# Attention inner loop: items of two key blocks instead of four, four PSUM slots instead of two, scores issued two items ahead

## The chip, the cores and the metric

The kernel runs on all 8 cores of one Trainium2 chip. The cores do not talk to each other: each takes one batch element and every second query block of 128 tokens of it. The metric is device time in microseconds (us) of the slowest core, for one execution of the whole layer.

## The reference

The layer has two branches. One is differential attention (8 heads, each with two score maps of key size 64 and a value size of 128), the other gated linear attention in chunks. Both outputs are normalised, gated, projected, merged, projected again and normalised. The change touches the attention alone:

```
def probs(q, k):
    s = einsum("bhqd,bhkd->bhqk", q, k) * 64 ** -0.5
    return softmax(where(k_pos <= q_pos, s, -inf))
p = probs(q1, k1) - lam * probs(q2, k2)
o = einsum("bhqk,bhkv->bhqv", p, v)          # then rms_norm(o), per head
```

There are 16 learned meta tokens ahead of 4096 real ones, in 4 batch elements, with a model width of 1024.

## The kernel before

The program is one straight list of instructions per engine. A helper, `S.op(engine, function, reads, writes)`, appends an instruction to its engine's list and puts the waits that its operands need in front of it. Every engine works off its own list in order, so the order in which the Python code emits operations sets the order on each engine. PSUM banks and SBUF tiles are tracked by a key each (`ps0` to `ps7`, `Pt00`, ...), whole banks and whole tiles.

Each core holds 34 key blocks: block 0 has the 16 meta tokens, blocks 1 to 17 the "other" tokens (those of the partner core, the first or last padded), blocks 18 to 33 its "own". For query block i (0 to 15) the kernel uses the meta block, i+1 other blocks and i+1 own blocks, and the last own block needs the causal mask.

The attention runs over four pairs of heads (`hp`). For each pair a first part projects K and V for all key blocks (lines 688 to 709, helper `rope` and `transposes`). A second part then runs over `items`. An item is one query block i, one head h of the pair, and a group of up to four key blocks. Groups are made separately from the meta block, the other list and the own list, so that a head of query block i has the meta item, ceil((i+1)/4) items of other blocks and as many of own blocks. i is the outer loop, h the inner one. Here "boundary" means the change from one head's last item to the next head's meta item; there are 32 for a pair of heads and 128 in all, and at half of them i changes too.

For an item:

- `emit_st` (line 747) puts one score matmul for each key block on TensorE (line 753, 256 columns: both score maps side by side). Two blocks fill one PSUM bank. Item n uses banks 0 and 1 if n is even, 2 and 3 if it is odd.
- `emit_exp_pv` (line 757) puts one exponential for each bank on ScalarE (line 769), for the item that ends in the causal block one multiplication with the triangle on GpSimd (line 775), and then two value matmuls for each key block on TensorE (line 784, 129 columns, the last of which sums the weights), accumulated in bank 4 or 5. At the first item of a head, a matmul of zeros (line 762) opens the accumulation.
- `finalize` (line 789), after the last item of a head: two reciprocals and two combinations on VectorE (lines 790, 792, 794, 797), then a square with its sum on ScalarE (line 800), and after the second head the logarithm and exponential of the norm (lines 804, 806) and the scaled outputs on VectorE (line 810).

The order around these is in lines 814 to 831: the scores of item n+1 are emitted before the exponentials and value matmuls of item n. At the first item of a query block, `q_proj(i + 1)` (line 714; eight matmuls at line 717, then `rope` on VectorE and GpSimd) is emitted ahead of that; and right before the scores of the next query block's first item, `q_tr` (line 722) emits two transposes on TensorE (line 724) and two copies on VectorE (lines 727, 730), for which those scores wait. The query operand lies in `QTz[i % 2]`.

After the four pairs come the gates, the two branch projections with their merge, and the output projection, all unchanged. The functions are printed below.

Of the kernel before, what the change touches and what calls it, by code (L numbers as in the profile page):

```python
# [9 lines left out]
AF = mybir.ActivationFunctionType  # L10
# [191 lines left out]
def build(S, debug=False, stop=None):  # L202
    nc = S.nc
# [48 lines left out]
    tri = sbuf(None, "tris", [128, 128], F32)  # L252
# [9 lines left out]
    PS = [None] * 8  # L262
# [6 lines left out]
    def pk(i, part="a"):  # L269
        return f"ps{i}"  # L270
# [4 lines left out]
    def ld(dst, src, key, q="sp"):  # L275
# [16 lines left out]
         reads=["lamt0"], writes=["lams0"])  # L292
    S.op("dve", lambda: nc.vector.reduce_sum(out=lams[:, 1:2], in_=lamt[:, 64:128], axis=AX.X),
         reads=["lamt1"], writes=["lams1"])
    S.op("act", lambda: nc.scalar.activation(out=lams[:, 2:4], in_=lams[:, 0:2], func=AF.Exp),
         reads=["lams0", "lams1"], writes=["lams23"])
# [9 lines left out]
    t = 16  # L306
# [4 lines left out]
    for ci, (t0, n) in enumerate(chunks):  # L311
        b = ci % 2
        S.dma("sp", lambda b=b, t0=t0, n=n: nc.sync.dma_start(out=xs[b][:, :, 0:n], in_=D["xT"][:, :, t0:t0 + n]),
              writes=[f"xs{b}"])
        S.op("act", lambda b=b, n=n: nc.scalar.activation(out=sq[b][:, :, 0:n], in_=xs[b][:, :, 0:n], func=AF.Square),
             reads=[f"xs{b}"], writes=[f"sq{b}"])
        for c in range(8):
            S.op("pe", lambda b=b, n=n, c=c: nc.tensor.matmul(PS[b][:, 0:n], lhsT=ones_bf[:, :], rhs=sq[b][:, c, 0:n],
                                                             start=(c == 0), stop=(c == 7)),
                 reads=[f"sq{b}", "ones_bf"], writes=[pk(b)])  # L320
        S.op("act", lambda b=b, n=n: nc.scalar.activation(out=rb[b][:, 0:n], in_=PS[b][:, 0:n], func=AF.Ln,
                                                          bias=EPS, scale=1.0 / 1024.0),
             reads=[pk(b)], writes=[f"rb{b}"])
        S.op("act", lambda b=b, n=n: nc.scalar.activation(out=rb[b][:, 0:n], in_=rb[b][:, 0:n], func=AF.Exp, scale=-0.5),
             reads=[f"rb{b}"], writes=[f"rb{b}"])
        for c in range(8):
            S.op("dve", lambda b=b, n=n, c=c, t0=t0: nc.vector.scalar_tensor_tensor(
                out=uT[:, c, t0:t0 + n], in0=xs[b][:, c, 0:n], scalar=normw[:, c:c + 1], in1=rb[b][:, 0:n],
# [21 lines left out]
    for c in range(8):  # L350
# [33 lines left out]
         writes=["smask"])  # L384
# [121 lines left out]
    for h in range(4):  # L506
# [3 lines left out]
         reads=["dec_pre1", "fcol"], writes=["a1"])  # L510
    for h in range(4):
        bank = 1 + (h // 2)
# [4 lines left out]
            reads=["kh_pre1", "v_pre1"], writes=[pk(bank, "ab"[h % 2])])  # L517
        S.op("dve", lambda h=h: nc.vector.tensor_scalar(out=junk[:], in0=Sst[:, h, :], scalar1=a1[:, h:h + 1],
                                                        scalar2=None, op0=ALU.mult),
             reads=[f"S{h}", "a1"], writes=["junk"])  # L520
        S.op("dve", lambda h=h, bank=bank, cs_=cs_: nc.vector.scalar_tensor_tensor(
            out=Sst[:, h, :], in0=PS[bank][:, cs_], scalar=fcol[:, 0:1], in1=junk[:], op0=ALU.mult, op1=ALU.add),
            reads=[pk(bank, "ab"[h % 2]), "junk", "fcol"], writes=[f"S{h}"])
# [158 lines left out]
    for hp in range(4):  # L682
# [31 lines left out]
        def q_proj(i):  # L714
            t0q = OWN0 + i * 128
            for c in range(8):
                S.op("pe", lambda c=c: nc.tensor.matmul(PS[6][:, 0:256], lhsT=uT[:, c, t0q:t0q + 128],
                                                        rhs=wq[:, c, :], start=(c == 0), stop=(c == 7)),
                     reads=["uT", wqk], writes=[pk(6)])
            return rope(6, 1 + NOTH + i, 128)  # L720
# [14 lines left out]
        for i in range(NOWN):  # L735
            qblk = 1 + NOTH + i
            for h in range(2):
                groups = [[(0, 0, 16)]]
                oth = [(1 + j, OTH0 + j * 128, 128) for j in range(i + 1)]
                own = [(1 + NOTH + j, OWN0 + j * 128, 128) for j in range(i + 1)]  # L740
                for lst in (oth, own):
                    for a in range(0, len(lst), 4):
                        groups.append(lst[a:a + 4])
                for gi, grp in enumerate(groups):
                    items.append(dict(i=i, h=h, grp=grp, first=(gi == 0), last=(gi == len(groups) - 1), qblk=qblk))

        def emit_st(it, r):
            i, h, grp = it["i"], it["h"], it["grp"]
            qt = QTz[i % 2]
            for s_, (kb, kt0, kbs) in enumerate(grp):  # L750
                bank = 2 * r + s_ // 2
                c0 = (s_ % 2) * 256
                S.op("pe", lambda bank=bank, c0=c0, kt0=kt0, kbs=kbs: nc.tensor.matmul(  # L753
                    PS[bank][0:kbs, c0:c0 + 256], lhsT=KT[:, h, kt0:kt0 + kbs], rhs=qt[:, h, :], start=True, stop=True),
                    reads=[f"KT{kb}", f"QT{i % 2}"], writes=[pk(bank)])

        def emit_exp_pv(it, r, ob):
            i, h, grp, qblk = it["i"], it["h"], it["grp"], it["qblk"]
            bs = grp[0][2]
            ncol = len(grp) * 128 if bs == 128 else 128  # L760
            if it["first"]:
                S.op("pe", lambda: nc.tensor.matmul(PS[4 + ob][:, 0:258], lhsT=zeros_bf[:, :],
                                                    rhs=Vaug[:, 1, :, :].rearrange("p a b -> p (a b)")[:, 0:258],
                                                    start=True, stop=False, skip_group_check=True),
                     reads=["zeros_bf", "Vones"], writes=[pk(4 + ob)])
            nbk = (len(grp) + 1) // 2
            for bi in range(nbk):
                nk = min(2, len(grp) - 2 * bi)
                S.op("act", lambda bi=bi, nk=nk: nc.scalar.activation(  # L769
                    out=Pt[bi][r][0:bs, 0:nk * 256], in_=PS[2 * r + bi][0:bs, 0:nk * 256], func=AF.Exp, scale=0.125),  # L770
                    reads=[pk(2 * r + bi)], writes=[f"Pt{bi}{r}"])
            if grp[-1][0] == qblk:
                s_ = len(grp) - 1
                bi, c0 = s_ // 2, (s_ % 2) * 256
                S.op("pool", lambda bi=bi, c0=c0: nc.gpsimd.tensor_tensor(  # L775
                    out=Pt[bi][r][:, c0:c0 + 256].rearrange("p (b t) -> p b t", t=128),
                    in0=Pt[bi][r][:, c0:c0 + 256].rearrange("p (b t) -> p b t", t=128),
                    in1=tri[:].unsqueeze(1).to_broadcast([128, 2, 128]), op=ALU.mult),
                    reads=[f"Pt{bi}{r}", "tri"], writes=[f"Pt{bi}{r}"])
            for s_, (kb, kt0, kbs) in enumerate(grp):  # L780
                bi, c0 = s_ // 2, (s_ % 2) * 256
                for b in range(2):
                    lastmm = it["last"] and s_ == len(grp) - 1 and b == 1
                    S.op("pe", lambda b=b, bi=bi, c0=c0, kb=kb, kbs=kbs, lastmm=lastmm: nc.tensor.matmul(  # L784
                        PS[4 + ob][:, b * 129:(b + 1) * 129], lhsT=Pt[bi][r][0:kbs, c0 + b * 128:c0 + (b + 1) * 128],
                        rhs=Vaug[0:kbs, kb, h, 0:129], start=False, stop=lastmm, skip_group_check=True),
                        reads=[f"Pt{bi}{r}", f"V{kb}", "Vones"], writes=[pk(4 + ob)])

        def finalize(i, h, ob):
            S.op("dve", lambda: nc.vector.reciprocal(rl[:, 0:1], PS[4 + ob][:, 128:129]),  # L790
# [12 lines left out]
            if h == 1:  # L803
# [4 lines left out]
                for h2 in range(2):  # L808
# [2 lines left out]
                        out=o_a[:, i, hh * 128:(hh + 1) * 128], in0=o2[:, h2, :], scalar=ssa[:, 2 + h2:3 + h2], in1=sw8[:],  # L811
                        op0=ALU.mult, op1=ALU.mult), reads=[f"o2{h2}", "ssar", "sw8"], writes=[f"o_a{i}"])

        qr = q_proj(0)
        q_tr(0, qr)
        emit_st(items[0], 0)
        qr_next = None
        for n_, it in enumerate(items):
            r = n_ % 2
            i, h = it["i"], it["h"]  # L820
            ob = (2 * i + h) % 2
            if it["first"] and h == 0 and i + 1 < NOWN:
                qr_next = q_proj(i + 1)
            if n_ + 1 < len(items):
                nx = items[n_ + 1]
                if nx["first"] and nx["h"] == 0:
                    q_tr(nx["i"], qr_next)
                emit_st(nx, (n_ + 1) % 2)
            emit_exp_pv(it, r, ob)
            if it["last"]:  # L830
                finalize(i, h, ob)
# [204 lines left out]
```

How the kernel before makes its waits and increments, by code:

```python
    def _wait_tok(self, e, tok):  # L54
        if tok[0] == "eng":
            _, pe_, ps_ = tok
            if self.rec:
                self.need.add((pe_, ps_))
                return
            val = self.sigmap[(pe_, ps_)]
            if self.waited[e].get(pe_, 0) >= val:
                return
            self.waited[e][pe_] = val
            self.eng(e).wait_ge(self.esems[pe_], val)
        else:
            _, q, idx, val = tok
            if self.rec:
                return
            key = (q, idx)
            if self.dma_waited[e].get(key, 0) >= val:
                return
            self.dma_waited[e][key] = val
            self.eng(e).wait_ge(self.dsems[q][idx], val)
# [37 lines left out]
    def op(self, e, fn, reads=(), writes=()):  # L111
        self.ninstr += 1
        for t in self._deps(e, reads, writes):
            self._wait_tok(e, t)
        s = self.seq[e]
        self.seq[e] += 1
        tok = ("eng", e, s)
        if not self.rec:
            ins = fn()
            if (e, s) in self.need_in:
                ins.then_inc(self.esems[e], 1)
                self.sigcount[e] += 1
                self.sigmap[(e, s)] = self.sigcount[e]
        self._commit(tok, reads, writes)
        return tok
# [1 line left out]
    def dma(self, q, fn, reads=(), writes=()):  # L127
# [10 lines left out]
        tok = ("dma", q, idx, val)  # L138
        if not self.rec:
            fn().then_inc(self.dsems[q][idx], 16)
        self._commit(tok, reads, writes)
```

## Time and profile before

| | |
|---|---|
| runs shown | 2884.14 and 2996.18 us, their middle 2940.16 us |
| profiled execution | 2886.14 us, span of its slowest core 2885.1 us |
| spans of the eight cores | 2869.2 to 2885.1 us |
| busy, share of the span | TensorE matmuls 68%, weight loads 42%, VectorE 25%, ScalarE 36%, GpSimd 20% |

The shares are means over stages with different limits. The attention lies between about 873 and 2253 us of the span, in four like stretches (one for each pair of heads) with the K and V projections between them. Weight loads overlap matmuls. In the rows further down, a time in square brackets is how long the engine had been idle before the row's first instruction, and the name behind the arrow is what released it. The profile's clock column is the clock that TensorE was granted, 1.00 for 2.4 GHz and 0.5 for 1.2 GHz.

### The profile page before, as it was taken

The numbers are of one execution on the slowest core, as the hardware profiler recorded it, in microseconds if no ns is written. First come the engines' busy times: TensorE is split into PE (matmuls) and PEld (weight loads), VectorE is DVE, ScalarE is ACT, GpSimd is POOL, SyncE is SP. The second block draws the span as 40 slices with busy tenths as digits, with TensorE's granted clock in tenths as the row PEclk, the third lists the DMA queues.
The fourth block names the chain that finished last, engine by engine and source line by source line (L and its number), as shares of the span: only waits on it lengthen the run. The fifth ranks groups of instructions, "written<-read, shape, count | busy, mean of one in ns | idle before, by whom it ended". The sixth has DMA issues, their size and how long they took to land.

```text
span 2885.1 us, 44337 instructions; the slowest of 8 cores (2869.2 to 2885.1 us)
## 1 busy us (share of the span) xinstructions
PE 1973.7 (68%) x13896; PEld 1218.6 (42%) x13896; DVE 724.9 (25%) x1797; ACT 1030.2 (36%) x2439; POOL 574.2 (20%) x1457
## 2 busy tenths in 40 slices
PE   2217584858396777967779677796777897777464
PEld 1103231313174555835568455674556453333221
DVE  4503324242332211322113221132211231111022
ACT  3302232323113566235662356623566331111011
POOL 0021112020262110621106211053110111222100
PEclk9997685858596999968999689896899998899776
DMA  4440000000111000010000100000000333333233
GB/s 121 124 61 1 1 1 1 1 1 1 17 23 16 1 2 2 9 15 1 1 1 9 16 1 1 1 2 1 1 2 2 26 34 30 30 30 30 44 117 110
DMA packets 93219, 63.72 MB, mean 22 GB/s; under 512 B 54192, under 2 KB 86464, under 8 KB 92992
## 3 DMA queue, kind: packets, MB, share of 16 engines
q0 software_dynamic: 68224, 25.25, 8.5%
q1 hardware_dynamic: 24768, 35.63, 3.9%
q8 instruction: 119, 1.95, 0.3%
q14 instruction: 108, 0.88, 0.1%
HBM read 77.73 MB, written 8.39 MB: 30 GB/s over the span
## 4 chain that ended last, share of the span: by engine, by line
PE 50%; DVE 13%; issue 11%; ACT 11%; DMA 8%; POOL 5%; DVEq 1%; ACTq 1%; SPq 0%; POOLq 0%
PE ps L784 10%; PE ps L896 8%; PE ps L753 8%; ACT arena L769 5%; PE ps L407 4%; PE ps L693 4%; PE ps L698 4%; PE ps L856 4%; DMA arena<-xo 2%; DMA arena<-w_in 2%; DVE arena L794 2%; DMA arena<-xT 2%; POOL arena L775 2%; DVE arena L797 1%; DMA arena<-w_ba 1%
## 5 line engine op out<-in xcount | busy, mean ns | idle before, releaser
L784 PE MATMUL ps<-arena 128*128 128x129 bf16 (+1 forms) x4608 | 489.2, 239 | 252.5 <-ACT arena L769 175.5
L769 ACT ACTIVATE arena<-ps 128x512 bf16<-128x512 f32 (+2 forms) x1280 | 606.2, 547 | 117.5 <-PE ps L753 115.0
L784 PEld LDWEIGHTS ps<-arena 128*128 128x128 bf16 (+1 forms) x4608 | 346.3, 106 | 398.6 <-issue 351.0
L753 PE MATMUL ps<-arena 128*128 128x256 bf16 (+1 forms) x2304 | 436.6, 305 | 60.5 <-DVE arena L730 60.5
L896 PE MATMUL ps<-arena 128*128 128x512 bf16 x1024 | 238.9, 398 | 66.4 <-DMA arena<-w_ba 66.4
L753 PEld LDWEIGHTS ps<-arena 128*128 128x128 bf16 (+1 forms) x2304 | 219.4, 107 | 121.3 <-issue 81.8
L775 POOL TENSOR_TENSOR arena<-arena 128x256 bf16<-128x256 bf16 x128 | 85.9, 671 | 690.8 <-ACT arena L769 690.8
L896 PEld LDWEIGHTS ps<-arena 128*128 128x128 bf16 x1024 | 103.5, 102 | 201.5 <-issue 92.3
L800 ACT ACTIVATE arena<-arena 128x128 f32<-128x128 f32 x128 | 39.6, 309 | 387.4 <-DVE arena L797 387.4
L693 PE MATMUL ps<-arena 128*128 128x256 bf16 (+1 forms) x1088 | 143.3, 275 | 17.8 <-DMA arena<-w_in 17.8
L652 POOL CAST arena<-arena 128x256 bf16<-128x256 f32 (+1 forms) x200 | 79.2, 396 | 365.9 <-DVE arena L650 313.7
L698 PE MATMUL ps<-arena 128*128 128x256 bf16 (+1 forms) x1088 | 143.3, 275 | 2.0 <-DMA arena<-w_in 2.0
L925 PE MATMUL ps<-arena 128*128 128x512 bf16 x256 | 85.9, 512 | 84.9 <-DVE arena L928 45.5
L701 ACT CAST arena<-ps 128x256 bf16<-128x256 f32 (+1 forms) x136 | 50.6, 372 | 243.0 <-PE ps L698 241.3
L790 DVE RECIPROCAL arena<-ps 128x1 f32<-128x1 f32 x128 | 21.6, 168 | 452.0 <-PE ps L784 447.2
L856 PE MATMUL ps<-arena 128*128 128x512 bf16 x512 | 122.6, 383 | 9.8 <-DMA arena<-w_in 9.8
L900 ACT ACTIVATE arena<-ps 128x512 f32<-128x512 f32 x64 | 38.1, 597 | 250.6 <-PE ps L896 217.8
L407 PE MATMUL ps<-arena 128*128 128x512 bf16 (+1 forms) x544 | 123.6, 389 | 0.0
L650 DVE COPY arena<-ps 128x256 f32<-128x256 f32 (+1 forms) x200 | 84.3, 422 | 133.1 <-PE ps L693 67.4
L698 PEld LDWEIGHTS ps<-arena 128*128 128x128 bf16 (+1 forms) x1088 | 107.2, 99 | 16.1 <-issue 2.4
L693 PEld LDWEIGHTS ps<-arena 128*128 128x128 bf16 (+1 forms) x1088 | 97.9, 98 | 31.6 <-issue 19.2
L727 DVE COPY arena<-ps 64x256 bf16<-64x256 bf16 x64 | 18.1, 283 | 368.6 <-PE ps L724 368.6
(126 smaller groups left out, 2292.4 us busy)
## 6 DMA issues: line engine op xcount, KB each, us to landing
arena<-xT SPq DMA_DIRECT2D x16, 1024.0 KB, 5.7
arena<-w_in POOLq DMA_DIRECT2D x40, 256.0 KB, 5.2
arena<-xo SPq DMA_DIRECT2D x16, 512.0 KB, 4.0
out<-arena SPq DMA_DIRECT2D x16, 512.0 KB, 2.9
arena<-w_in POOLq DMA_DIRECT2D x12, 512.0 KB, 9.8
arena<-w_in POOLq DMA_DIRECT2D x16, 128.0 KB, 4.1
arena<-w_ba POOLq DMA_DIRECT2D x8, 256.0 KB, 4.7
arena<-w_bb POOLq DMA_DIRECT2D x8, 256.0 KB, 5.6
```

What stands on the lines that cost most here:

```text
L407: S.op("pe", lambda c=c, j=j, half=half, bank=bank: nc.tensor.matmul(PS[bank][0:bs, :], lhsT=uT[:, c, t0 + j * bs:t0 + (j + 1) * bs], rhs= ...
L650: S.op("dve", lambda: nc.vector.tensor_copy(kf[r][0:bs, :], PS[src_bank][0:bs, 0:256]), reads=[pk(src_bank)], writes=[f"kf{r}"])
L652: S.op("pool", lambda: nc.gpsimd.tensor_copy(kbb[r][0:bs, :], kf[r][0:bs, :]), reads=[f"kf{r}"], writes=[f"kbb{r}"])
L693: S.op("pe", lambda c=c, t0=t0, bs=bs, kbank=kbank: nc.tensor.matmul(PS[kbank][0:bs, 0:256], lhsT=uT[:, c, t0:t0 + bs], rhs=wk_sb[:, c, :] ...
L698: S.op("pe", lambda c=c, t0=t0, bs=bs, vbank=vbank: nc.tensor.matmul(PS[vbank][0:bs, 0:256], lhsT=uT[:, c, t0:t0 + bs], rhs=wv_sb[:, c, :] ...
L753: S.op("pe", lambda bank=bank, c0=c0, kt0=kt0, kbs=kbs: nc.tensor.matmul(PS[bank][0:kbs, c0:c0 + 256], lhsT=KT[:, h, kt0:kt0 + kbs], rhs=q ...
L769: S.op("act", lambda bi=bi, nk=nk: nc.scalar.activation(out=Pt[bi][r][0:bs, 0:nk * 256], in_=PS[2 * r + bi][0:bs, 0:nk * 256], func=AF.Exp ...
L775: S.op("pool", lambda bi=bi, c0=c0: nc.gpsimd.tensor_tensor(out=Pt[bi][r][:, c0:c0 + 256].rearrange("p (b t) -> p b t", t=128), in0=Pt[bi] ...
L784: S.op("pe", lambda b=b, bi=bi, c0=c0, kb=kb, kbs=kbs, lastmm=lastmm: nc.tensor.matmul(PS[4 + ob][:, b * 129:(b + 1) * 129], lhsT=Pt[bi][r ...
L856: S.op("pe", lambda k=k, wb=wb, ts_=ts_, g=g: nc.tensor.matmul(PS[g][:, :], lhsT=wz[wb][:, k, :], rhs=uT[:, k, ts_], start=(k == 0), stop= ...
L896: S.op("pe", lambda n_=n_, k=k, src=src, sl=sl, wb=wb, ph4=ph4: nc.tensor.matmul(PS[ph4 + n_][:, :], lhsT=wc[n_][wb][:, k, :], rhs=src[:, ...
L925: S.op("pe", lambda k=k, i=i, half=half, bank=bank: nc.tensor.matmul(PS[bank][:, :], lhsT=mT[:, k, i * 128:(i + 1) * 128], rhs=wout_sb[:, ...
```

## The change

Groups are made of two key blocks at most instead of four. Each item then needs one PSUM bank; item n uses bank n mod 4, and the probability tile `Pt[r // 2][r % 2]` with r = n mod 4 (the same four tiles as before). One exponential serves an item. The scores of items 0 and 1 are emitted ahead of the loop, and in the loop the scores of item n+2 are emitted before the exponential and value matmuls of item n. `q_tr` moves with them: it is emitted ahead of the scores of the next query block's first item, now at the last but one item of the query block. `finalize` and `q_proj` keep their places.

```
-                    for a in range(0, len(lst), 4):
-                        groups.append(lst[a:a + 4])
+                    for a in range(0, len(lst), 2):
+                        groups.append(lst[a:a + 2])
...
-                bank = 2 * r + s_ // 2
+                bank = r
...
-            nbk = (len(grp) + 1) // 2
-            for bi in range(nbk):
-                nk = min(2, len(grp) - 2 * bi)
-                S.op("act", lambda bi=bi, nk=nk: nc.scalar.activation(
-                    out=Pt[bi][r][0:bs, 0:nk * 256], in_=PS[2 * r + bi][0:bs, 0:nk * 256], func=AF.Exp, scale=0.125),
-                    reads=[pk(2 * r + bi)], writes=[f"Pt{bi}{r}"])
+            nk = len(grp)
+            ptile = Pt[r // 2][r % 2]
+            pkey = f"Pt{r}"
+            S.op("act", lambda: nc.scalar.activation(
+                out=ptile[0:bs, 0:nk * 256], in_=PS[r][0:bs, 0:nk * 256], func=AF.Exp, scale=0.125),
+                reads=[pk(r)], writes=[pkey])
...
+        LA = 2
         qr = q_proj(0)
         q_tr(0, qr)
-        emit_st(items[0], 0)
+        for n0 in range(LA):
+            emit_st(items[n0], n0 % 4)
         qr_next = None
         for n_, it in enumerate(items):
-            r = n_ % 2
+            r = n_ % 4
...
-            if n_ + 1 < len(items):
-                nx = items[n_ + 1]
+            if n_ + LA < len(items):
+                nx = items[n_ + LA]
                 if nx["first"] and nx["h"] == 0:
                     q_tr(nx["i"], qr_next)
-                emit_st(nx, (n_ + 1) % 2)
+                emit_st(nx, (n_ + LA) % 4)
             emit_exp_pv(it, r, ob)
```

The triangle multiplication and the value matmuls read `ptile` in the same way as they read `Pt[bi][r]` before; their number and shapes do not change.

## Rows read from the trace of the kernel before

**Rows 1.** Spans of the cores, with the mean granted TensorE clock.

```profile
core 0: 2885.1 us, clock 0.843
```

**Rows 2.** Busy time by stretch, core 0; columns named in the first line; the first pair of heads.

```profile
core 0: us, PE busy (x) PEld busy (x) DVE busy (x) ACT busy (x) POOL busy (x), PEclk, DMA share, GB/s
873.00:1163.00 290.00, 213.18 (x1927) 157.29 (x1926) 56.25 (x203) 167.97 (x414) 43.34 (x108) 0.85 0.03 4
```

**Rows 3.** The same view, start of the first pair (query blocks 0 to 3).

```profile
872.00:925.00 53.00, 35.40 (x215) 21.88 (x215) 15.14 (x54) 19.27 (x60) 10.83 (x28) 0.61 0.15 17
```

**Rows 4.** Waits over all four attention stretches: who waited for whom, us, times, longest us.

```profile
ACT arena L800 <- DVE arena L797: 387.4, 128, 4.0
PE ps L784 <- ACT arena L769: 175.5, 130, 2.3
ACT arena L769 <- PE ps L753: 115.0, 169, 7.2
PE ps L784 <- POOL arena L775: 61.1, 68, 2.3
PE ps L753 <- DVE arena L730: 60.5, 64, 1.3
```

**Rows 5.** Waits of ScalarE in the first pair, its start left out.

```profile
ACT arena L769 <- PE ps L753: 20.2, 40, 0.9
```

**Rows 6.** Timeline of ScalarE, from several heads: start us, duration us, operation, count, idle before.

```profile
881.27 0.38 ACT L769 ACTIVATE arena<-ps 128x256 bf16<-128x256 f32 x1 [0.73 <-PE ps L753]
...
1008.49 2.58 ACT L769 ACTIVATE arena<-ps 128x512 bf16<-128x512 f32 x5 [0.41 <-PE ps L753]
...
1065.89 3.59 ACT L769 ACTIVATE arena<-ps 16x256 bf16<-16x256 f32 x8
1070.10 3.35 ACT L769 ACTIVATE arena<-ps 128x512 bf16<-128x512 f32 x7 [0.62 <-PE ps L753]
...
2241.62 8.29 ACT L769 ACTIVATE arena<-ps 16x256 bf16<-16x256 f32 x17
```

**Rows 7.** Timeline at a boundary inside one query block (i = 12, first to second head).

```profile
1073.59 0.67 POOL L775 TENSOR_TENSOR arena<-arena 128x256 bf16<-128x256 bf16 x1 [4.61 <-ACT arena L769]
...
1074.41 0.27 PE L784 MATMUL ps<-arena 128*128 128x129 bf16 x2 [0.50 <-POOL arena L775]
...
1076.89 0.37 PE L784 MATMUL ps<-arena 16*128 16x129 bf16 x2 [1.57 <-ACT arena L769]
```

**Rows 8.** Timeline at a boundary where the query block changes (i = 11 to 12).

```profile
1061.54 0.28 PE L724 MATMUL ps<-arena 128*128 128x128 bf16 x2
...
1062.29 0.67 POOL L775 TENSOR_TENSOR arena<-arena 128x256 bf16<-128x256 bf16 x1 [10.09 <-ACT arena L769]
...
1062.75 0.27 PE L753 MATMUL ps<-arena 128*16 128x256 bf16 x1 [0.94 <-DVE arena L730]
1062.95 0.63 PE L784 MATMUL ps<-arena 128*128 128x129 bf16 x8
...
1063.69 0.17 DVE L790 RECIPROCAL arena<-ps 128x1 f32<-128x1 f32 x1 [1.08 <-PE ps L784]
```

**Rows 9.** Timeline of TensorE, two full groups in a row at full clock.

```profile
1059.99 0.62 PE L784 MATMUL ps<-arena 128*128 128x129 bf16 x8
...
1060.88 0.82 PE L784 MATMUL ps<-arena 128*128 128x129 bf16 x8
```

**Rows 10.** Timeline after a boundary, TensorE at half clock: two groups and ScalarE.

```profile
1078.03 1.07 PE L784 MATMUL ps<-arena 128*128 128x129 bf16 x8
...
1079.68 1.52 ACT L769 ACTIVATE arena<-ps 128x512 bf16<-128x512 f32 x3 [0.64 <-PE ps L753]
1079.74 0.81 PE L784 MATMUL ps<-arena 128*128 128x129 bf16 x8
```

**Rows 11.** Timeline of a short head (i = 1, first head).

```profile
888.53 0.67 POOL L775 TENSOR_TENSOR arena<-arena 128x256 bf16<-128x256 bf16 x1
889.35 0.59 PE L784 MATMUL ps<-arena 128*128 128x129 bf16 x4 [2.29 <-POOL arena L775]
```

More of the change, by code:

```diff
@@ L765, in emit_exp_pv @@
                      reads=["zeros_bf", "Vones"], writes=[pk(4 + ob)])
-            nbk = (len(grp) + 1) // 2
-            for bi in range(nbk):
-                nk = min(2, len(grp) - 2 * bi)
-                S.op("act", lambda bi=bi, nk=nk: nc.scalar.activation(
-                    out=Pt[bi][r][0:bs, 0:nk * 256], in_=PS[2 * r + bi][0:bs, 0:nk * 256], func=AF.Exp, scale=0.125),
-                    reads=[pk(2 * r + bi)], writes=[f"Pt{bi}{r}"])
-            if grp[-1][0] == qblk:
[L773 to L777, printed above, removed]
+            nk = len(grp)
@@ new lines, in emit_exp_pv @@
+            ptile = Pt[r // 2][r % 2]
[3 more added lines that the diff above has]
+                reads=[pk(r)], writes=[pkey])
+            if grp[-1][0] == qblk:
+                c0 = (len(grp) - 1) * 256
+                S.op("pool", lambda c0=c0: nc.gpsimd.tensor_tensor(
+                    out=ptile[:, c0:c0 + 256].rearrange("p (b t) -> p b t", t=128),
+                    in0=ptile[:, c0:c0 + 256].rearrange("p (b t) -> p b t", t=128),
@@ L778, in emit_exp_pv @@
                     in1=tri[:].unsqueeze(1).to_broadcast([128, 2, 128]), op=ALU.mult),
-                    reads=[f"Pt{bi}{r}", "tri"], writes=[f"Pt{bi}{r}"])
+                    reads=[pkey, "tri"], writes=[pkey])
             for s_, (kb, kt0, kbs) in enumerate(grp):
-                bi, c0 = s_ // 2, (s_ % 2) * 256
+                c0 = s_ * 256
                 for b in range(2):
                     lastmm = it["last"] and s_ == len(grp) - 1 and b == 1
-                    S.op("pe", lambda b=b, bi=bi, c0=c0, kb=kb, kbs=kbs, lastmm=lastmm: nc.tensor.matmul(
-                        PS[4 + ob][:, b * 129:(b + 1) * 129], lhsT=Pt[bi][r][0:kbs, c0 + b * 128:c0 + (b + 1) * 128],
+                    S.op("pe", lambda b=b, c0=c0, kb=kb, kbs=kbs, lastmm=lastmm: nc.tensor.matmul(
+                        PS[4 + ob][:, b * 129:(b + 1) * 129], lhsT=ptile[0:kbs, c0 + b * 128:c0 + (b + 1) * 128],
@@ L786, in emit_exp_pv @@
                         rhs=Vaug[0:kbs, kb, h, 0:129], start=False, stop=lastmm, skip_group_check=True),
-                        reads=[f"Pt{bi}{r}", f"V{kb}", "Vones"], writes=[pk(4 + ob)])
+                        reads=[pkey, f"V{kb}", "Vones"], writes=[pk(4 + ob)])
         def finalize(i, h, ob):
```

## The prediction, made before the changed kernel was run

> **What bounds the kernel now.** The spans first [rows 1]: the slowest core needs 2885.1 us at a mean granted clock of 0.843, and the others are within 16 us, so I argue on core 0. The profiled execution took 2886.14 us, 1.04 us more than its span. The middle of the two runs shown, 2940.16, is 54 above it (they lie 112 apart), so my sum is made against 2886.
>
> Then busy time by stretch. One pair of heads takes 290 us, in which TensorE is busy 213 and ScalarE 168 [rows 2]; four pairs make about 1160 us, the stage that the change touches. Neither engine is full, so I turn to the waits [rows 4]. The three large ones are ScalarE's: 387.4 us at 128 places where the square of line 800 waits for VectorE's line 797; TensorE's 175.5 us at line 784, for exponentials; and 115.0 us where exponentials (line 769) wait for scores (line 753).
>
> The timeline says which engine is the chain. In the last head of a pair, 17 exponentials (meta and 16 of two blocks) run in 8.29 us without a gap [rows 6], 0.49 each, or 0.98 for four blocks. TensorE at full clock goes from one group's value matmuls to the next's in 1060.88 - 1059.99 = 0.89 us [rows 9]. So with the clock at 1.00 ScalarE is the bound and TensorE follows closely. At half clock the same step takes 1079.74 - 1078.03 = 1.71 us [rows 10]: there TensorE is the bound, and ScalarE waits 0.64 in each group. At a boundary all is latency: last exponential, triangle (0.67), last value matmuls, four VectorE steps, square, exponential of the next meta item. TensorE sits idle there for 0.50 and then 1.57 us [rows 7]. A head's time is therefore ScalarE's busy time, plus the boundary (387.4 / 128 = 3.0 us), plus its waits for scores. I count on ScalarE's chain.
>
> **What lookahead can't touch.** The square of line 800 stands in ScalarE's queue ahead of the next head's exponentials, before and after, because `finalize` is emitted right after the head's last item. However early the next head's scores are ready, no exponential of it runs until VectorE has finished. The largest wait, 387.4 us, stays, and with it TensorE's idle time at boundaries. Numbers and shapes of all instructions stay too: a list of m blocks gave ceil(m/2) exponentials and still does, and matmuls, triangles and DMAs are the same. No queue gets an instruction more, and waits on semaphores stay at one for each bank and tile. These edits I cost at nothing; ScalarE's busy time is the cover of TensorE's part of them.
>
> **How deep the lookahead is.** In blocks it hardly grows. Before, when a full group's value matmuls start, four more blocks have been scored, so eight are in flight. After, items n, n+1 and n+2 are in flight: six blocks, in three of the four slots, as item n+3 is emitted only after item n's value matmuls. For full groups nothing is won. TensorE must bring scores of two blocks within 0.98 us of the end of exponential n, and needs roughly 0.1 to start, 0.22 for four value matmuls, 0.22 for two score matmuls (quarters of 0.89) and 0.2 until they are seen, 0.75 in all: it fits.
>
> What is won is at **short groups**. Where a list leaves one block over (lists of 5, 9, 13), the next item has one short exponential, and the scores after it come too late: 0.62 us of idle time. Two over (6, 10, 14) cost 0.41 [rows 6]. With items of two, two more exponentials are always covered. For a pair that is 6 heads x 0.62 = 3.7 and 6 x 0.41 = 2.5. Heads with lists of 1 to 4 blocks show gaps up to 0.73 [rows 6]; I take six gaps of 0.5, 3.0. Not all of it reaches the end: in the first head of an early query block the triangle waits for GpSimd, which is busy with `rope` of the next queries, and TensorE idles 2.29 us for it [rows 11]; 0.8 of the 3.0 I strike out. So 8.4 us a pair, **33.6 us** in all. Bounds: nothing (if the late scores have another cause), and all of it with the struck part, 37.
>
> The rest is what the half clock makes. A pair's waits for scores without its start are 20.2 us [rows 5]; less 9.2 leaves 11, about 44 for four pairs. There TensorE is behind by its own work (1.71 against 0.98), and an order that does the same work in other slices brings no block earlier. At the restart after a boundary four blocks have been scored ahead in both versions. I take 0; bounds 0 and 44.
>
> **What is moved.** `q_tr` comes one item earlier, with its transposes and VectorE copies, and TensorE stands 0.94 us for these copies [rows 8], 60.5 us in 64 places [rows 4]. Behind the wait are queued the next meta scores, and now also the value matmuls of the last but one item, the scores of the next head's first other blocks, and only then the masked value matmuls. Before, the wait ran beside last exponential and triangle: triangle done at 1062.96, value matmuls from 1062.95, line 790 at 1063.69 [rows 8]. With a last list of 3 or 4 blocks over, the transposes start where they did, and the two score matmuls of the new head come in front of the masked ones: 0.22 later at full clock, 0.43 at half. With 1 or 2 over, `q_tr` begins an item earlier than before, which pays for this. On VectorE the copies pass no `finalize`. The cost lies on the chain, since line 790 follows. 32 places x 0.22 = 7, and at most 64 x 0.43 = 27; at least nothing. I take **10**. At the other 64 boundaries the two score matmuls fall into the 0.50 us in which TensorE waits for the triangle [rows 7], and cost nothing; without that cover they would cost 0.22 each, 14.
>
> At the start of a pair the scores of item 1 now precede `q_proj(1)`, but the triangle of the first head waits for `rope` again; 0.
>
> **The sum.** 2886 - 33.6 + 10 = **2862 us**, 0.8% less. With the bounds alone: from 2886 - 37 = 2849 to 2886 + 27 = 2913.
>
> **The clock, and a rule against the change.** The granted clock is 0.85 in the attention of the first pair [rows 2], and 0.61 in its first 53 us [rows 3], where heads are short and TensorE idles most. Elsewhere it falls to 1.2 GHz for a few us after boundaries. The Trainium skill, "TensorE: Matmul & The Clock Gate", section "A second HAM failure mode: psum-queue depth-cycling", says that a kernel that cycled through PSUM banks idled so often between groups of matmuls that its clock went up and down. By that rule four slots of one bank, with TensorE waiting after every four value matmuls, would be slower; the trace agrees only that both levels occur.
>
> **Rivals.**
> 1. The clock gains. TensorE idles less inside heads, fewer stretches at half clock follow, or the blocks in flight bridge them, and the 44 us go as well: 2862 - 44 = 2818 us, as far as 2886 - 37 - 44 = 2805. For it: each such gap is next to idle time. Against: the 2 us idle at boundaries remain, and the clock falls there. 22%.
> 2. The earlier `q_tr` eats the gain. If the 0.94 us wait no longer hides behind exponential and triangle, because the value matmuls queued behind it are late, it enters the chain at up to 64 places: 60.5 - 33.6 = 27 slower, 2913 us; halfway, 2886. Against: scores and exponentials of the last items are emitted ahead of it. 11%.
> 3. The other side: the clock falls in full groups. Finer slices make TensorE stop twice as often for exponentials; if it is then granted 1.2 GHz, a group of four blocks costs 1.71 in place of 0.98, 0.73 us more. There are about 512 such groups (1024 exponentials of two blocks). It decides from (58 + 24) / 0.73 = 112 groups, 22% of them; all of them give 2862 + 374 = 3236 us, a third 2987. Against: TensorE already waits between halves of a group. 7%.
> 4. The forecast: short groups are filled, boundaries and half clock stay. 60%.
>
> **How the numbers follow.** A measurement of this kernel can tell about 2%, 58 us, from no change: faster means under 2828, slower over 2944. Faster is rival 1 and a little of the forecast's lower edge, 0.25; slower is rival 3, 0.07; the rest 0.68. The forecast's own range is 2845 to 2895. For 8 in 10 I reach down over rival 1 to 2803, and up to 2916, which takes in rival 2 and a middle of runs that stands 54 above the profiled execution, as it does before.
>
> **What would show it.** Waits for scores at line 769 down from 115.0 to about 80, with no 0.62 or 0.41 gaps at the end of the other list while the clock is 1.00, and the 0.64 gaps still there at 0.5. The wait of line 800 for line 797 unchanged or up by about 10. TensorE's wait for line 730 still near 60. Exponentials x1280, score matmuls x2304, value matmuls x4608. Granted clock in the attention near 0.85. I am wrong if the boundary waits change by over 30 us in sum, if the half-clock gaps vanish (rival 1), if line 790 starts over half a microsecond later where the query block changes (rival 2), or if the clock falls under 0.8 (rival 3).

## The result, and the profile after

The changed kernel is slower by 0.42%: the ratio to the kernel before is 1.0042, 95% interval 1.0032 to 1.0053, or 12 us. The medians are 2898.5 us (18 runs) and 2887.7 us (17 runs). The ratios here and below leave disturbed runs out and the medians don't, so kernels are compared by ratio. I forecast 2862 us, 24 below the profiled execution of before. The median lies inside the wide range (2803 to 2916 us), 3.5 us above the forecast's own range (2845 to 2895), and the change is under the 2% line, but it is on the other side of zero.

The spans of the changed kernel (core, span, mean granted clock), against 2885.1 and 0.843 in [rows 1]. Core 0 is compared with core 0 below, and sums are means over the eight cores, whose spans average 2887.5 us after 2875.3.

```profile
core 0: 2892.5 us, clock 0.840
...
core 7: 2900.3 us, clock 0.837
```

The waits of core 0 over the attention stages, as in [rows 4] (engine and line, what it waited for: us, times, longest; line 800 is now 799, 797 is 796, 784 is 783 and 775 is 774):

```profile
ACT arena L799 <- DVE arena L796: 409.3, 128, 4.5
PE ps L783 <- ACT arena L769: 205.6, 139, 2.5
ACT arena L769 <- PE ps L753: 85.9, 189, 7.2
PE ps L753 <- DVE arena L730: 60.4, 64, 1.3
PE ps L783 <- POOL arena L774: 52.9, 67, 1.8
```

The waits of exponentials for scores fell by 29 us, nearly as forecast (115 to about 80). The wait of the square for VectorE rose by 22, where I had said "unchanged or up by about 10". The copies' wait stayed at 60, as forecast.

ScalarE's timeline in core 0 shows the steady state (start us, duration us, operation, count, idle before). The first rows are a head after a boundary, with TensorE at half clock; the last is a head with lists of 13 blocks at full clock:

```profile
1055.46 1.85 ACT L769 ACTIVATE arena<-ps 16x256 bf16<-16x256 f32 x4
1057.61 0.60 ACT L769 ACTIVATE arena<-ps 128x512 bf16<-128x512 f32 x1 [0.30 <-PE ps L753]
1058.47 0.60 ACT L769 ACTIVATE arena<-ps 128x512 bf16<-128x512 f32 x1 [0.26 <-PE ps L753]
...
1060.15 3.07 ACT L769 ACTIVATE arena<-ps 128x512 bf16<-128x512 f32 x6 [0.22 <-PE ps L753]
...
1067.17 7.11 ACT L769 ACTIVATE arena<-ps 16x256 bf16<-16x256 f32 x15
```

At full clock all 15 exponentials of the head run without a gap; before, the same head stopped for 0.62 after the eighth [rows 6]. At half clock the old pattern was two exponentials in 1.08 us and then 0.64 of idle time; in the kernel before, the row ahead of the 0.64 us gap of [rows 10] is

```profile
1077.96 1.08 ACT L769 ACTIVATE arena<-ps 128x512 bf16<-128x512 f32 x2 [0.26 <-PE ps L753]
```

It has become one exponential in 0.60 us and then 0.26 of idle time: 0.86 for two blocks, 1.72 for four, what it was. The smaller count of idle time is in part an accounting matter. Exponentials that follow each other at once come every 0.49 us, one that stands alone takes 0.60, so part of the idle time moved into ScalarE's busy time.

Now the boundary. This is query block 0, second head, in core 0 of the changed kernel, where `q_tr` for the next query block is due:

```profile
877.72 0.89 ACT L769 ACTIVATE arena<-ps 16x256 bf16<-16x256 f32 x3
...
878.75 0.67 POOL L774 TENSOR_TENSOR arena<-arena 128x256 bf16<-128x256 bf16 x1 [3.26 <-ACT arena L769]
...
879.85 0.37 PE L753 MATMUL ps<-arena 128*16 128x256 bf16 x1 [0.93 <-DVE arena L730]
880.15 0.40 PE L783 MATMUL ps<-arena 128*128 128x129 bf16 x2
880.35 0.63 PE L753 MATMUL ps<-arena 128*128 128x256 bf16 x2
880.77 0.42 PE L783 MATMUL ps<-arena 128*128 128x129 bf16 x2
...
881.30 0.17 DVE L789 RECIPROCAL arena<-ps 128x1 f32<-128x1 f32 x1 [1.59 <-PE ps L783]
```

The same place in the kernel before, of which [rows 6] show the last exponential at 881.27:

```profile
881.80 0.67 POOL L775 TENSOR_TENSOR arena<-arena 128x256 bf16<-128x256 bf16 x1 [4.11 <-ACT arena L769]
...
882.49 0.37 PE L753 MATMUL ps<-arena 128*16 128x256 bf16 x1 [0.93 <-DVE arena L730]
882.79 0.40 PE L784 MATMUL ps<-arena 128*128 128x129 bf16 x2
...
883.29 0.17 DVE L790 RECIPROCAL arena<-ps 128x1 f32<-128x1 f32 x1 [0.95 <-PE ps L784]
```

After the change the three exponentials run without the 0.73 us gap and end at 878.61, and the triangle is done at 879.42. But VectorE starts 2.69 us after the last exponential, in place of 1.64. Behind the 0.93 us wait for the copies TensorE now has the meta scores, the value matmuls of the last item but one, and the new head's scores (880.35) before it comes to the masked value matmuls at 880.77. The head gains 0.73 and gives back 1.05. Counted from the start of the triangle, 0.41 of the 1.06 us more (2.55 after 1.49) is the copies' wait: counted from the meta item's value matmuls the triangle starts 0.85 us earlier than before, but the transposes only 0.40, so the wait now ends after the triangle instead of with it. Another 0.20 is the value matmuls of the last item but one, and 0.42 the new head's scores.

The same for large heads is small but there. Where query block 11 changes to 12 in the changed kernel:

```profile
1063.37 0.67 POOL L774 TENSOR_TENSOR arena<-arena 128x256 bf16<-128x256 bf16 x1 [10.15 <-ACT arena L769]
...
1063.82 0.27 PE L753 MATMUL ps<-arena 128*16 128x256 bf16 x1 [0.93 <-DVE arena L730]
1064.02 0.40 PE L783 MATMUL ps<-arena 128*128 128x129 bf16 x4
1064.26 0.38 PE L753 MATMUL ps<-arena 128*128 128x256 bf16 x2
1064.48 0.39 PE L783 MATMUL ps<-arena 128*128 128x129 bf16 x4
...
1064.98 0.17 DVE L789 RECIPROCAL arena<-ps 128x1 f32<-128x1 f32 x1 [1.30 <-PE ps L783]
```

From the start of the triangle to line 789 it takes 1.61 us; before it took 1063.69 - 1062.29 = 1.40 [rows 8]. The difference is about the 0.22 of two score matmuls that I had worked out.

Summed over the 128 heads (each quantity taken from the timeline of every core, mean of eight cores, us). "Exponentials" is from a head's first to its last, busy and gaps; "tail" is from its last exponential to its square; half clock is the time with a granted clock of 0.5 between a pair's first and last exponential, four pairs, mean of eight cores. The texts put on record ahead of the runs count it on some of the cores and have 369 or 371 us where all eight give 374, and 147 where they give 140.

```
                       busy   gaps   tail   all heads   half clock   mean span
before                606.5   89.7  387.0     1157.7        352        2875.3
changed               617.1   65.5  408.2     1165.3        374        2887.5
  lists 5,9,13 and 1  change of busy + gaps: -12.2
  lists 6,10,14 and 2                        -11.6
  other lists                                +10.2
  tail, query blocks 0 to 3                  +17.5 (108.2 to 125.7)
  tail, the others, first head               +0.1
  tail, the others, second head              +3.6
```

So the change won 24 us of exponentials and gaps at short groups, lost 10 in the heads in which it had nothing to fill, and lost 21 in the tail. Another 5 us lie outside the heads, half between the pairs and half behind the attention.

The 24 and the 21 must not be read apart. In query blocks 0 and 1 the exponentials end 12.7 us earlier in sum and the tail is 14.6 longer, so these heads gained nothing. The first head of query block 1 shows why: its exponentials take 1.33 us in place of 2.10, its tail 4.50 in place of 3.76, because the triangle still stands behind `rope` on GpSimd, as in [rows 11]. The lists of 5 blocks and more with a short group won 11. Taken whole, the heads of query blocks 0 to 3 lost 6.5 us, the larger ones together 1, and the rest of the program 5.

### The profile page after: what moved, and what is told of

Its sections match the earlier page's. It is cut to its first block, busy times and chain, and to the rows that moved or that the text cites. A ratio compares the mean times of both kernels' runs of the same rounds, so it can differ in the third digit from the quotient of the medians.

```text
span 2900.3 us, 44312 instructions; the slowest of 8 cores (2878.5 to 2900.3 us)
## 1 busy us (share of the span) xinstructions
PE 1982.4 (68%) x13896; PEld 1189.9 (41%) x13896; DVE 724.5 (25%) x1797; ACT 1043.2 (36%) x2439; POOL 574.2 (20%) x1457
## 4 chain that ended last, share of the span: by engine, by line
PE 46%; ACT 14%; DVE 13%; issue 11%; DMA 9%; POOL 5%; DVEq 1%; ACTq 1%; SPq 0%; POOLq 0%
PE ps L783 9%; PE ps L897 8%; ACT arena L769 8%; PE ps L753 7%; PE ps L407 4%; PE ps L693 4%; PE ps L698 4%; PE ps L857 4%; DMA arena<-xo 2%; DMA arena<-xT 2%; DVE arena L793 2%; DMA arena<-w_in 2%; DVE arena L796 2%; POOL arena L774 2%; DMA arena<-w_ba 1%
## 5 line engine op out<-in xcount | busy, mean ns | idle before, releaser
L783 PE MATMUL ps<-arena 128*128 128x129 bf16 (+1 forms) x4608 | 537.7, 241 | 257.5 <-ACT arena L769 202.9
L769 ACT ACTIVATE arena<-ps 128x512 bf16<-128x512 f32 (+2 forms) x1280 | 617.6, 547 | 93.8 <-PE ps L753 86.3
L753 PE MATMUL ps<-arena 128*128 128x256 bf16 (+1 forms) x2304 | 529.1, 308 | 60.4 <-DVE arena L730 60.4
L693 PE MATMUL ps<-arena 128*128 128x256 bf16 (+1 forms) x1088 | 144.9, 277 | 17.6 <-DMA arena<-w_in 17.6
L698 PE MATMUL ps<-arena 128*128 128x256 bf16 (+1 forms) x1088 | 144.9, 277 | 2.4 <-DMA arena<-w_in 2.4
L411 ACT CAST arena<-ps 128x512 bf16<-128x512 f32 (+1 forms) x68 | 39.9, 587 | 197.4 <-PE ps L407 196.1
```

Source lines behind the costliest of these rows:

```text
L693: S.op("pe", lambda c=c, t0=t0, bs=bs, kbank=kbank: nc.tensor.matmul(PS[kbank][0:bs, 0:256], lhsT=uT[:, c, t0:t0 + bs], rhs=wk_sb[:, c, :] ...
L698: S.op("pe", lambda c=c, t0=t0, bs=bs, vbank=vbank: nc.tensor.matmul(PS[vbank][0:bs, 0:256], lhsT=uT[:, c, t0:t0 + bs], rhs=wv_sb[:, c, :] ...
L769: S.op("act", lambda: nc.scalar.activation(out=ptile[0:bs, 0:nk * 256], in_=PS[r][0:bs, 0:nk * 256], func=AF.Exp, scale=0.125), reads=[pk( ...
L783: S.op("pe", lambda b=b, c0=c0, kb=kb, kbs=kbs, lastmm=lastmm: nc.tensor.matmul(PS[4 + ob][:, b * 129:(b + 1) * 129], lhsT=ptile[0:kbs, c0 ...
```

## The experiments

I set two theories against each other. **Order:** what stands in front of the masked value matmuls in TensorE's list lengthens the path from the last exponential to the square; that alone turned a gain into a loss. **Clock:** the finer slices leave TensorE longer at 1.2 GHz (374 us against 352 in the attention), and this explains it.

**One item of lookahead** with items of two blocks:

```
-        LA = 2
+        LA = 1
```

> The changed kernel with the lookahead set back from two items to one, items of two key blocks kept. Both theories (order at the boundary, and clock) agree here: the scores of item n+1 then become ready about 0.75 us after the end of exponential n-1, while exponential n ends 0.49 us after it, so each of the 1024 exponentials of two blocks waits about 0.25 us for scores. Expected 3100 us (3050 to 3180), the waits of line 769 for scores above 200 us. If it stays under 2950, the second item of lookahead is worth little and my picture of the steady state is wrong.

Ratio 1.0868 (1.0816 to 1.0921), median 3137.9 us. In core 0:

```profile
ACT arena L769 <- PE ps L753: 257.8, 552, 7.2
```

In the forecast's range, though the waits are half as many as I said (552) and about twice as long. So the picture of the steady state holds in the main: the change is two things, smaller items, which with one item of lookahead cost 8.7%, and a second item of lookahead, which buys nearly all of it back. It restored most of the depth that the kernel before had in blocks (six after eight) rather than adding to it. Three items ahead, eight blocks, was not run on the changed kernel by itself.

**The copies put back** to the last item's step:

```
+                if not (nx["first"] and nx["h"] == 0):
+                    pv_ = items[n_ + LA - 1]
+                    if pv_["first"] and pv_["h"] == 0 and n_ > 0:
+                        q_tr(pv_["i"], qr_next)
+                        emit_st(pv_, (n_ + LA - 1) % 4)
+                    emit_st(nx, (n_ + LA) % 4)
```

> The changed kernel with the transposes and copies of the next query block (and the scores of its meta item) put back to the last item's step, where the kernel before has them; the scores of the new head's item 1 follow them, still ahead of the last value matmuls. Order theory: the loss sits in the wait of the square for VectorE, 387 before and 408 after, mostly in heads where the query block changes; 6 to 15 us of it come back, 2884 to 2893 us in place of 2898.5. Clock theory: the order at the boundary doesn't matter, 2896 to 2901 us and half-clock time in the attention as in the changed kernel (about 369 us).

Ratio 1.0082 (1.0051 to 1.0112): slower than the changed kernel's 1.0042, against both expectations, though its interval just meets the changed kernel's (1.0032 to 1.0053). The tail grew from 408.2 to 419.6. The earlier place of the copies, which I had taken for half of the cost, helps; putting them later places wait, meta scores and the new head's scores together right in front of the masked value matmuls. The run moves the meta scores with the copies, so it doesn't price the copies alone.

**The new head's scores behind the masked value matmuls:**

```
-                emit_st(nx, (n_ + LA) % 4)
+            if nx is not None and not it["last"]:
+                emit_st(nx, (n_ + LA) % 4)
             emit_exp_pv(it, r, ob)
+            if nx is not None and it["last"]:
+                emit_st(nx, (n_ + LA) % 4)
```

> The changed kernel, but at the last item of each head the scores of item n+2 are emitted behind the masked value matmuls in place of ahead of them. Order theory: 0.2 us at full and 0.4 us at half clock come back where the query block changes, 64 x 0.2 to 0.4 = 13 to 26 at most, half of it hidden where the triangle ends last: 2886 to 2893 us. Clock theory: 2896 to 2901 us.

Ratio 0.9951 (0.9929 to 0.9972), 0.9% under the changed kernel and 0.5% under before: 26 us for one matmul group moved by one place, 128 times. That is more than either theory had forecast. Core 0:

```profile
ACT arena L799 <- DVE arena L796: 391.3, 128, 4.5
PE ps L783 <- ACT arena L769: 170.5, 127, 2.3
ACT arena L769 <- PE ps L753: 74.4, 149, 7.4
```

At the boundary looked at above, the masked value matmuls follow the others at once. From the last exponential to line 789 it now takes 2.27 us, after 2.69 in the changed kernel and 1.64 before: of the 1.05 us the scores' place was 0.42, and 0.63 stays.

```profile
877.87 0.37 PE L753 MATMUL ps<-arena 128*16 128x256 bf16 x1 [0.93 <-DVE arena L730]
878.18 0.62 PE L783 MATMUL ps<-arena 128*128 128x129 bf16 x4
878.59 0.63 PE L753 MATMUL ps<-arena 128*128 128x256 bf16 x2
878.90 0.17 DVE L789 RECIPROCAL arena<-ps 128x1 f32<-128x1 f32 x1 [1.17 <-PE ps L783]
```

The mean span fell by 22.6 us (2887.5 to 2864.9). In the heads 24 us came off, 17.3 of them in the tail and 7 in exponentials and gaps; outside them 2 came off between the stages, and 4 were added ahead of the attention and behind it, where nothing was changed. Half-clock time fell from 374 to 338 us, less than the 352 of the kernel before. So neither the small items nor the four slots let the clock fall, for this kernel has both: the scores' place did. With it 5 of the 10 us came back that heads without a short group had lost. In the first heads of lists of 5 blocks and more the tail is 130.8 both ways: there the triangle ends last and the scores hide, as I had said. In the second heads of these lists it is 148.1 before, 151.7 changed and 142.4 here: the scores cost 9 us, and without them these heads are 6 better than before. In query blocks 0 and 1, 10.9 of the 14.6 us stay: that part of the tail is a gain that never reached the head's end, and not a cost of the scores.

**Filler for the clock:** six matmuls of zeros behind each head's last value matmuls, 768 more instructions in all. They write bank 7, which the transposes of `q_tr` use too:

```
             if it["last"]:
+                for _f in range(6):
+                    S.op("pe", lambda: nc.tensor.matmul(PS[7][:, 0:256], lhsT=zeros_bf[:, :],
+                                                        rhs=Vaug[:, 1, :, :].rearrange("p a b -> p (a b)")[:, 0:256],
+                                                        start=True, stop=True),
+                         reads=["zeros_bf", "Vones"], writes=[pk(7)])
                 finalize(i, h, ob)
```

> The changed kernel with six extra matmuls of 256 columns (zeros, into a spare PSUM bank, 768 in all) behind the last value matmuls of each head, where TensorE waits for the norm. They take 0.65 us at full and 1.3 us at half clock of a wait of 1.6. Clock theory: TensorE stays at 2.4 GHz longer, half-clock time in the attention falls from about 369 to under 250 us, and 0.43 of each such microsecond comes back: 2898 - 50 = 2850 us (2830 to 2875). Order theory: the clock may rise, but the loss against before (12 us) is not made of it; what the clock gives here it would give the kernel before as well. Without an effect on the clock: 2898 to 2915 us.

> The kernel before the change, with the same six extra matmuls behind each head's last value matmuls that took the changed kernel from 2898 to 2837 us and its half-clock time in the attention from 371 to 147 us. It separates the two theories: if the clock explains why the change lost, then with the clock held up in both the change must win by its 30 us or so of filled gaps, so this kernel would take 2855 to 2865 us, above 2837. If the order at the boundary explains it (its cost of about 20 us in the square's wait is there at any clock), the two stay as far apart as they were, and this one takes 2822 to 2835 us.

> The changed kernel with item n+2's scores behind the masked value matmuls at the last item of a head (2871 us by itself) and the six extra matmuls. Order theory: 25 us less than the changed kernel with the extra matmuls alone, 2807 to 2818 us. Clock theory: those 27 us were a better clock, which the filler gives anyway, so 2832 to 2840 us.

Ratios: changed kernel with filler 0.9803 (0.9770 to 0.9837), before with filler 0.9777 (0.9740 to 0.9814), the kernel with scores behind and filler 0.9679 (0.9646 to 0.9713). Busy time and clock of the first pair, the same window for the three (start and end, length, busy us and instructions of TensorE, weight loads, VectorE, ScalarE, GpSimd, clock, DMA share, GB/s), first the changed kernel with filler:

```profile
872.00:1155.00 283.00, 221.51 (x2223) 155.96 (x2222) 60.57 (x215) 168.37 (x421) 51.78 (x139) 0.96 0.02 3
```

before with filler:

```profile
872.00:1155.00 283.00, 222.68 (x2236) 168.31 (x2237) 61.09 (x216) 167.07 (x417) 53.30 (x146) 0.98 0.02 3
```

scores behind, with filler:

```profile
872.00:1155.00 283.00, 223.82 (x2254) 157.60 (x2253) 62.52 (x221) 168.41 (x423) 54.80 (x149) 0.97 0.02 3
```

Without filler the changed kernel's first pair runs at 0.82:

```profile
870.00:1164.00 294.00, 214.90 (x1922) 150.39 (x1923) 56.04 (x203) 170.36 (x412) 43.53 (x108) 0.82 0.02 3
```

Half-clock time falls to 140, 90 and 81 us, from 374, 352 and 338. The clock is worth over 2% in both kernels: 69 us of mean span for 234 us less of half clock in the changed kernel, 66 for 262 in the kernel before, 81 for 257 with the scores behind, 0.25 to 0.31 each, with the filler's own cost in it.

The pair that I had meant to decide between the theories doesn't. The profiled mean spans with filler are 2818.5 us (changed) and 2809.4 (before), 9 apart after 12, and the intervals of the ratios overlap; but the filler left the changed kernel 50 us more of half clock, by the same prices worth 13 to 16 us. The third kernel does better: with the scores behind and filler, half clock is like that of the kernel before (81 and 90 us), and it is 25 us faster than that one (2784.3) and 34 faster than the changed kernel. So the loss hangs on the scores' place, and both theories hold a part. As an estimate from these prices, the 36 us more of half clock that the scores' place makes are worth 9 to 11 of its 22.6 us, and the 22 us more against the kernel before 6 of the 12. The rest is the longer path itself.

**The copies far ahead,** at the first item of the second head:

```
+            if it["first"] and h == 1 and i + 1 < NOWN:
+                q_tr(i + 1, qr_next)
```

> As the kernel of 2871 us (new head's scores behind the masked value matmuls), and the transposes and copies for the next query block put at the first item of the second head, far ahead of the scores that need them. TensorE's 60 us wait for line 730 vanishes. The second head's square waits 11.6 us longer in sum than the first's for lists of 5 blocks and more, and by about 10 us in the short ones: 2850 us (2842 to 2858). If the 60 us were off the chain altogether, 2868 to 2874.

> The kernel before the change, with the transposes and copies for the next query block at the first item of the second head. The square's wait at the second heads is 17 us longer in sum than at the first: 2888 - 20 = 2868 us (2860 to 2878). Beside the last kernel it says what the change is worth without the copies' wait: about 18 us.

With scores behind and early copies: 0.9893 (0.9846 to 0.9940); before with early copies: 0.9929 (0.9899 to 0.9959). They gained 17 and 20 us by the ratios; 21 and 20 were expected. The second heads' tail for lists of 5 and more fell from 142.4 to 131.0, level with the first heads' 130.8. The remaining 0.4% between the two kernels (10 us, where I had said 18) is not clear of the intervals. The changed kernel with early copies alone, its scores left where they are, was not run.

**The norm out of ScalarE's way.** The forecast rested on the claim that the 387 us wait of the square holds the boundary whatever is scored ahead. Here the norm of a finished head is emitted behind the third item of the next:

```
+        def fin_norm(i, h):
             S.op("act", lambda: nc.scalar.activation(out=junk2[:], in_=o2[:, h, :], func=AF.Square,
...
+            since += 1
+            if pend is not None and since >= 3:
+                fin_norm(*pend)
+                pend = None
             if it["last"]:
                 finalize(i, h, ob)
+                pend, since = (i, h), 0
```

> The kernel before the change, with the norm of a finished head (square, logarithm, exponential, scaling) emitted behind the third item of the next head in place of right after the last item. It tests the part of my account that says that the 387 us wait of the square is what holds the boundary, and that lookahead in scores can't touch it. ScalarE then has the next head's meta exponential (0.36 us) to run while triangle, value matmuls and VectorE work; the scores of the next item come about 1.7 us after the last exponential, so 1.35 us of idle time stay in place of 3.0: 128 x 1.65 = 211 us less, 2675 us (2620 to 2730). If the boundary is held by something else (VectorE, the PSUM bank of the output), under 60 us come back.

> The changed kernel with the same deferred norm, and the copies for the next query block at the first item of the second head. Now two exponentials of the next head (0.36 and 0.49 us) are scored ahead of the masked value matmuls, so 0.85 us of idle time stay: 2610 us (2550 to 2670), and 50 us or more below the kernel before with the same deferral. Here the order that cost the change its gain should turn into one that pays.

> As the last kernel, but with the scores of the new head's item 1 behind the masked value matmuls, which was 27 us better while the norm stood in front of the next head's exponentials. With the norm out of the way ScalarE has only the meta exponential to run in the gap: 30 to 60 us slower than the last kernel, 2655 us. If it is faster than that one, delaying the masked value matmuls is a cost by itself, whatever ScalarE has in its queue.

> The changed kernel with deferred norm and early copies, and scores issued three items ahead, which uses all four slots. One more exponential (0.49 us) covers the gap at each boundary, at most 128 x 0.49 = 63 us; but 0.22 us of scores more stand in front of the masked value matmuls, which delays nothing that ScalarE waits for now. 2575 us (2540 to 2620). If TensorE's own work has become the bound by then, no change against two items ahead.

Ratios: before with deferred norm 0.9248 (0.9176 to 0.9320); changed with deferred norm and early copies 0.9144 (0.9075 to 0.9213); the same with scores behind 0.9188 (0.9141 to 0.9236); the same as the second with three items ahead 0.9031 (0.8981 to 0.9081). The claim holds: moving the norm alone brought 7.5%. Part of that is the clock: half-clock time fell from 352 to 75 us, at 0.25 to 0.31 each some 70 to 85 of the 211 us of mean span. With it out of the way the order that cost the change its gain is no longer worse; the profiled mean spans are 2629 us with scores ahead and 2645 behind, though the intervals overlap. Times 2888 us the ratios are 2671, 2641, 2653 and 2608 us, each inside what was forecast, but the differences are smaller than I had said: the changed kernel is 30 us under the kernel before with the same deferral and not 50, scores behind cost 13 and not 30 to 60, and the third item of lookahead brought 33 of at most 63. Three items ahead is the best kernel of the study, 9.7% under before, with profiled spans of 2594 to 2609 us. Its boundary where the query block changes, core 0 (the square is now line 801):

```profile
1029.80 0.27 PE L783 MATMUL ps<-arena 128*128 128x129 bf16 x2 [0.48 <-POOL arena L774]
...
1031.48 0.31 ACT L801 ACTIVATE arena<-arena 128x128 f32<-128x128 f32 x1 [1.37 <-DVE arena L796]
...
1032.41 7.06 ACT L769 ACTIVATE arena<-ps 128x512 bf16<-128x512 f32 x15
1032.57 0.83 DVE L811 SCALAR_TENSOR_TENSOR arena<-arena 128x128 bf16<-128x128 f32 x2 [0.86 <-ACT arena L807]
1033.15 0.39 PE L783 MATMUL ps<-arena 128*128 128x129 bf16 x4 [0.44 <-ACT arena L769]
```

```profile
ACT arena L801 <- DVE arena L796: 200.9, 126, 2.9
...
ACT arena L769 <- PE ps L753: 46.6, 31, 7.2
```

ScalarE's wait at the square is 1.37 us in place of about 3 (200.9 in sum after 387.4), and its waits for scores are 31 (46.6 us) in place of 169 (115.0 us). The square still catches up with VectorE, so emitting it one item later may give more; that was not tried.

## Why the prediction was wrong

The forecast was 24 us less, the result 12 us more. The kernel with the scores behind splits the 36 us in two. Without the scores in front of the masked value matmuls the change is worth 14 us by the ratios, where I had counted 33.6. The scores' place costs 26, where I had taken 10.

- **What bounds it.** Right. ScalarE's chain with its boundaries carries the attention; the deferred norm showed the part on which lookahead has no hold.
- **Depth in blocks.** Right: no more blocks in flight than before, and with one item ahead the smaller items cost 8.7%.
- **Short groups, -33.6 us.** A step that failed, by its size. The gaps were filled: the 0.62 and 0.41 gaps vanished at full clock, and exponentials and gaps there are 24 us shorter. But 12.7 of these lie in query blocks 0 and 1, where the triangle on GpSimd, the copies and TensorE's order hold the end of the head and not the exponentials; I had struck out only 0.8 of 3.0 us a pair for that. The lists of 5 blocks and more, for which I had 6.2 us a pair or 24.8, gave 11. The heads of query blocks 0 to 3 as a whole went from 199.9 to 206.4 us.
- **Half clock, 0.** Wrong by about 10 us. I had argued that the same work in other slices brings no block earlier, which is so: 1.72 us for four blocks both ways. What I had not counted is that TensorE is longer at half clock (352 to 374 us), and the heads where nothing could be filled lost 10 us. Moving the scores behind took half clock to 338 us and 5 of the 10 away, so this is in part a cost of the next step.
- **What is moved, +10 us.** The step that failed most plainly, for it turned the sign. I priced the two score matmuls in front of the masked value matmuls by one large head (0.22, measured 0.21 there), at 32 places, and took the longer boundary to cost nothing further. Undoing their place alone gave 26 us by the ratios: 17.3 in the tail, 7 in exponentials and gaps. In a head of three items the copies' wait, value matmuls and new scores all come after the only exponentials, so nothing covers them: 1.05 us, of which 0.42 are the scores, as priced at half clock, and 0.63 the copies' wait and the value matmuls, for which I had nothing. In the sum of the tail part of the cost is hidden, because the other second heads are 6 us better than before once the scores are out of the way, which I put down to the earlier copies.
- **First heads, 0.** Right for lists of 5 and more, 130.7 and 130.8 us. In query blocks 0 to 3 the tail of the first heads grew from 55.1 to 61.9 us, nearly all of it the filled gaps that did not reach the end.
- **The rivals.** The second, "the earlier `q_tr` eats the gain", had the nearest result (2913 us, or 2886 at half its strength) and half of the right mechanism: value matmuls late behind a wait at the boundary. The larger part was the scores; the copies' wait did enter the chain in the shortest heads, and in the others the earlier copies helped. The third, the clock falling in full groups, happened in small: 22 us more, far from the 112 groups from which it decides. On the rule of the Trainium skill that spoke against the change ("TensorE: Matmul & The Clock Gate", "A second HAM failure mode: psum-queue depth-cycling"): a granted clock of 0.82 in the changed kernel's first pair against 0.85 in [rows 2] goes its way, but the kernel with the scores behind cycles through the same four banks and has less half clock than the kernel before, 338 against 352 us. So no run here shows that the cycling lowered the clock.

## What to carry to other kernels

Before pricing a deeper lookahead, list what it puts in front of the last consumer at each boundary of the loop, in the shortest trip as well as in the longest: here a score issued early was free only where that consumer was late anyway. Ask also whether a filled gap reaches the end of the trip: in the shortest heads it didn't. Count lookahead in work and not in items. And ask first which instruction stands in the bounding engine's queue at the boundary: here a square that could run three items later was worth 7.5%, the change of the pipeline by itself nothing.

## What the runs showed of the hardware

768 matmuls of zeros, whose results nobody reads, made the kernel 2.4% faster (changed kernel, 1.0042 to 0.9803): in the first pair the granted clock went from 0.82 to 0.96. And a group of one or two score matmuls, moved behind the masked value matmuls at each boundary, took time at half clock from 374 to 338 us with no work added or removed. ScalarE's exponentials of 128x512 start every 0.49 us when they follow each other but take 0.60 alone, so its busy time rises when a pipeline is cut into separate steps (606.5 to 617.1 us here, 671.9 with one item ahead) with no work added; idle time and busy time have to be read together.
